# Gate arrays made between the last rows of the routing stage's up pass, in place of a stage of their own

**Profile.** The page is one execution under the profiler, slowest core; times in us unless marked ns, Lnnn a source line. Parts: engine busy times, 40 slices in busy tenths (PEclk is TensorE's granted clock), DMA queues, the critical chain, the costliest instruction groups (busy, mean ns, idle before and its releaser), DMA issues. The chain is left out here.

```text
span 4225.7 us, 70360 instructions
## 1 busy us (share of the span) xinstructions
PE 3761.1 (89%) x26360; PEld 3661.6 (87%) x26360; DVE 2382.4 (56%) x3018; ACT 1321.3 (31%) x1375; POOL 2015.0 (48%) x1034
## 2 busy tenths in 40 slices
PE   6999966579978989999955999999999999999993
PEld 6999945359878888989955999999999999999993
DVE  5222145520125666600096788887877888878874
ACT  3111034311124555554322332323233223232321
POOL 1000033214435777778865455555554555555541
PEclk8999967669989999999987999999999999999996
DMA  4222011323213555555515788887777888788776
GB/s 162 103 102 94 22 58 36 81 79 124 96 70 136 180 179 179 179 188 202 192 81 202 282 312 312 303 319 301 296 295 293 315 303 314 301 303 317 300 275 204
DMA packets 256324, 854.85 MB, mean 202 GB/s; under 512 B 26848, under 2 KB 109600, under 8 KB 182786
## 3 DMA queue, kind: packets, MB, share of 16 engines
q1 hardware_dynamic: 183422, 542.41, 35.9%
q0 software_dynamic: 49504, 288.04, 17.3%
q10 hardware_dynamic: 23332, 23.56, 1.6%
HBM read 788.61 MB, written 65.25 MB: 202 GB/s over the span
## 5 line engine op out<-in xcount | busy, mean ns | idle before, releaser
L1893 POOL DMA_INDIRECT fetched<-in_v,at x256 | 503.1, 1965 | 544.7 <-DVE total L2015 483.4
L2015 DVE SCALAR_TENSOR_TENSOR total<-fetched,coef_s,total 128x2048 f32<-128x2048 f32 x256 | 601.8, 2351 | 262.5 <-DMA fetched<-in_v,at 188.0
L2083 PE MATMUL bank<-coef_hi,act_hi 128*128 128x320 f32 x2048 | 638.8, 312 | 29.7 <-DVE coef_lo L2002 15.0
L108 PE MATMUL bank<-act_hi,u_hi 128*128 128x320 f32 x2048 | 631.0, 308 | 23.3 <-DVE u_lo L1987 23.3
L2083 PE MATMUL bank<-coef_lo,act_hi 128*128 128x320 f32 x2048 | 636.0, 311 | 0.0
L2083 PE MATMUL bank<-coef_hi,act_lo 128*128 128x320 f32 x2048 | 635.7, 310 | 0.0
L108 PE MATMUL bank<-act_lo,u_hi 128*128 128x320 f32 x2048 | 631.0, 308 | 0.0
L108 PE MATMUL bank<-act_hi,u_lo 128*128 128x320 f32 x2048 | 630.9, 308 | 0.0
L1897 POOL DMA_INDIRECT hot_s<-hot_scratch,at x256 | 431.3, 1685 | 311.6 <-DVE coef_s L2008 233.0
L1504 POOL TENSOR_TENSOR first_lo<-first_raw,first_hi 128x1024 fp32r<-128x1024 f32 x128 | 322.9, 2530 | 199.2 <-ACT first_hi L1464 199.2
L2083 PEld LDWEIGHTS bank<-coef_hi,act_hi 128*128 128x128 f32 x2048 | 387.8, 189 | 33.9 <-issue 17.7
(11 more groups left out here) (375 smaller groups left out, 8964.2 us busy)
## 6 DMA issues: line engine op xcount, KB each, us to landing
raw_u<-in_u_t SPq DMA_DIRECT2D x128, 1024.0 KB, 7.5
raw_v<-in_v SPq DMA_DIRECT2D x128, 1024.0 KB
first_raw<-in_u_t SPq DMA_DIRECT2D x64, 1024.0 KB, 4.8
rt_raw<-in_u_t SPq DMA_DIRECT2D x64, 1024.0 KB, 4.8
gates_scratch<-ga_out SPq DMA_DIRECT2D x5, 4096.0 KB, 11.2
gates<-gates_scratch SPq DMA_DIRECT2D x64, 320.0 KB, 6.3
proj_raw<-in_w_in SPq DMA_DIRECT2D x7, 2496.0 KB, 9.4
mh_raw<-in_w_out SPq DMA_DIRECT2D x16, 1024.0 KB, 4.9
```

Of the source, the lines that this page charges most:

```text
L108: last = pe.matmul(out, stationary(a, k), moving(b, k), start=(k == 0 and n == 0), stop=(k == KC - 1 and n == len(PASSES) - 1))
L1893: pool.indirect_dma_start(fetched[:, k % 2, :], None, c.d.v, bass.IndirectOffsetOnAxis(ap=at[:, s, k:k + 1], axis=0)).then_inc(fetched_her ...
L2015: dve.scalar_tensor_tensor(out=total[:, :], in0=fetched[:, k % 2, :], scalar=coef_s[:, k:k + 1], in1=total[:, :], op0=ALU.mult, op1=ALU.ad ...
L2083: last = pe.matmul(c.bank[:, 4 + m, 0:DENSE], v_chunk(a, q % 2, r, m), coef[z][:, r, :], start=(r == 0 and n == 0), stop=(r == ROWS - 1 an ...
```

**Timings so far.**

| | us |
|---|---|
| median of three runs | 4229.57 (4229.19 to 4229.65) |
| the profiled execution | 4227.37 |
| its span | 4225.7 |
| routing stage, first product to last | 1296.6 to 2115.0 |
| stage of the gate arrays, first product to the issue of its last store | 2125.2 to 2283.3 |
| experts, first product | 2305.4 |

**Computes.**

```python
def block(xt):
    q = (xt @ w_q).reshape(TB, PEER_HEADS, 2, PEER_HALF)
    s = jnp.einsum('thpd,hpnd->thpn', q, sub_keys).astype(jnp.float32)
    sv, si = lax.top_k(s, K)
    cand = sv[:, :, 0, :, None] + sv[:, :, 1, None, :]
    cand_idx = si[:, :, 0, :, None] * PEER_N_KEYS + si[:, :, 1, None, :]
    best, pos = lax.top_k(cand.reshape(TB, PEER_HEADS, K * K), K)
    idx = jnp.take_along_axis(cand_idx.reshape(TB, PEER_HEADS, K * K), pos, axis=-1)
    gate = jax.nn.softmax(best, axis=-1).reshape(TB, PEER_HEADS * K)
    idx = idx.reshape(TB, PEER_HEADS * K)
    u_e = u[idx]
    v_e = v[idx]
    act = jax.nn.gelu(jnp.einsum('td,ted->te', xt, u_e).astype(jnp.float32), approximate=False)
    coef = (gate * act).astype(xt.dtype)
    return jnp.einsum('te,ted->td', coef, v_e)
```

**Patch.**

`gate_arrays` is gone. The routing stage takes 60 of its 128 rows last, in five groups of 12, and in each group the first eight rows are each followed by one step of eight tokens' gate arrays. One ranked tile now has 12 rows beside it instead of 16, and there are 8 early rows instead of 12. In the last 60 rows VectorE makes the remainders that GpSimd made, and one of the two comparisons, eight tokens at once; GpSimd makes the other, one token at a time with the gate multiplied in, by a `tensor_scalar` of two operations with a number per partition. The loops of the rows before are unrolled four times instead of twice. The two slots of weights now live through to the experts stage, and the routing stage also loads, rounds and splits the first two rows for it. The query, the keys, the scores and the pairs of the ranking share one tensor, which is reused as the single slot for a group's arrays (there were two).

```diff
@@ -1351,10 +1350,17 @@
 DENSE = TOKENS - SPARSE
 SPARSE_TILES = SPARSE // P
 ROUTE_TILES = (0, P, 2 * P, 3 * P, TOKENS - P)
-EARLY_ROWS = 12
-TILE_ROWS = 16
+EARLY_ROWS = 8
+TILE_ROWS = 12
 FETCH = 8
 BATCHES = SEL // FETCH
+GROUP = 64
+GROUPS = DENSE // GROUP
+STEP = 8
+GROUP_STEPS = GROUP // STEP
+GROUP_ROWS = 12
+LATE = EARLY_ROWS + TILES * TILE_ROWS
+FIRST_ROWS = 2
...
-def route(nc, c, slot0):
+def route(nc, c, raw, u):
 
     ctx, sb, sem = stage(nc)
     HP = 2 * PHEADS
     with ctx:
-        query = sb("rt_query", [P, PHEADS, P])
-        keys = sb("rt_keys", [P, PHEADS, N_KEYS])
-        score = sb("rt_score", [P, HP, N_KEYS])
+        space = sb("rt_space", [P, N_KEYS * GROUP])
+        out = space[:, :].rearrange("p (i t) -> p i t", t=GROUP)
+        query, keys = (space[:, n * PHEADS * P:(n + 1) * PHEADS * P].rearrange("p (h n) -> p h n", n=P) for n in range(2))
+        score, pair, hit = (space[:, n * HP * P:(n + 1) * HP * P] for n in range(1, 4))
+        score = score.rearrange("p (s n) -> p s n", n=N_KEYS)
+        pair = pair.rearrange("p (h n) -> p h n", h=PHEADS)
+        hits = [x.rearrange("p h (a b) -> p h a b", b=TOPK) for x in (pair, hit.rearrange("p (h n) -> p h n", h=PHEADS))]
+        second = c.query_t[:, :, :].rearrange("p h t -> p (h t)")[:, 0:2 * STEP * N_KEYS].rearrange(
+            "p (s t n) -> p s t n", s=2, t=STEP)
+        first = sb("rt_first", [P, 2, STEP, N_KEYS])
         top = sb("rt_top", [P, HP, TOPK])
...
-        late = EARLY_ROWS + TILES * TILE_ROWS
-
-        def rows(eng, first, end, row):
-
-            with eng.Fori(first // 2, end // 2) as i:
-                for s in range(2):
-                    row(i * 2 + s, s, True)
-
-        def last_rows(eng, row):
-
-            rows(eng, late, N_KEYS - 2, row)
-            for s in range(2):
-                row(N_KEYS - 2 + s, s, False)
-
-        def rows_of(eng, i, row):
+
+        def rows(eng, begin, end, row):
+
+            with eng.Fori(begin // 4, end // 4) as i:
+                for s in range(4):
+                    row(i * 4 + s, s % 2)
+
+        def tile_rows(eng, i, row):
 
             rows(eng, EARLY_ROWS + i * TILE_ROWS, EARLY_ROWS + (i + 1) * TILE_ROWS, row)
+
+        def group_rows(eng, row):
+
+            with eng.Fori(0, GROUPS - 1) as g:
+                for j in range(GROUP_ROWS):
+                    row(g, j, g * GROUP_ROWS + (LATE + j), j % 2, False)
+            for j in range(GROUP_ROWS):
+                row(GROUPS - 1, j, N_KEYS - GROUP_ROWS + j, j % 2, True)
 
         @block.sync
         def _(sp):
-            def load(r, s):
-                sp.wait_ge(u_split, r * 2 + 2)
+            def load(row, r, s):
                 sp.sem_inc(c.held, 1)
-                sp.dma_start(raw[s][:, :, :], c.d.u_t[bass.ds(r, 1)].rearrange("a p k e -> (a p) k e")).then_inc(raw_here[s], 16)
-
-            def row(r, s, more):
-                if more:
-                    load(r + 2, s)
-
-            sp.dma_start(keys[:, :, :], c.d.sub_keys).then_inc(const_here, 16)
+                sp.dma_start(raw[s][:, :, :], c.d.u_t[bass.ds(row, 1)].rearrange("a p k e -> (a p) k e")).then_inc(raw_here[s], 16)
+
+            def row(r, s):
+                sp.wait_ge(u_split_pool, r * 2 + 6)
+                load(r + 2, r + 2, s)
+
+            def group_row(g, j, r, s, last):
+                sp.wait_ge(u_split_dve, r * 2 + (6 - 2 * LATE))
+                if last and j >= GROUP_ROWS - 2:
+                    load(r + 2 - N_KEYS, r + 2, s)
+                else:
+                    load(r + 2, r + 2, s)
+                if j == GROUP_STEPS:
+                    sp.wait_ge(arrays_moved, g * GROUP_STEPS + (GROUP_STEPS + 2))
+                    sp.sem_inc(c.held, 1)
+                    sp.dma_start(c.d.gates[bass.ds(g, 1)].rearrange("a j i t -> (a j) i t"), out).then_inc(gates_stored, 16)
+
+            sp.dma_start(keys, c.d.sub_keys).then_inc(const_here, 16)
             sp.dma_start(rank16[:, :], c.d.rank16).then_inc(const_here, 16)
             sp.dma_start(number[:, :], c.d.number).then_inc(const_here, 16)
-            load(0, 0)
-            load(1, 1)
-            rows(sp, 0, late, row)
-            last_rows(sp, row)
+            load(0, 0, 0)
+            load(1, 1, 1)
+            rows(sp, 0, LATE, row)
+            group_rows(sp, group_row)
             for s in range(2):
                 sp.wait_ge(hot_stored[s], 8 * N_KEYS + 16)
+            sp.wait_ge(gates_stored, 16 * GROUPS + 16)
...
+            def move_arrays(g, q):
+                if q == 0:
+                    act.wait_ge(gates_stored, g * 16 + 16)
+                act.wait_ge(arrayed, g * GROUP_STEPS + (q + 3))
+                act.sem_inc(c.held, 1)
+                b = 2 * (q % 2)
+                act.activation(out[:, :, q * STEP:(q + 1) * STEP],
+                               c.bank[:, b:b + 2, :].rearrange("p b (t i) -> p i (b t)", i=N_KEYS), ACT.Copy).then_inc(arrays_moved, 1)
+
+            def group_row(g, j, r, s, last):
+                if 1 <= j <= GROUP_STEPS:
+                    move_arrays(g, j - 1)
+                row(r, s)
...
-                rows_of(act, i, row)
-            last_rows(act, row)
+                tile_rows(act, i, row)
+            group_rows(act, group_row)
...
-                    pool.tensor_tensor(u[LO][s][at], raw[s][at], u[HI][s][at].bitcast(F32), ALU.subtract).then_inc(u_split, 1)
-
-            def row(r, s, more):
-                if more:
-                    u_lo(r + 2, s)
-
-            u_lo(0, 0)
-            u_lo(1, 1)
-            rows(pool, 0, late, row)
-            last_rows(pool, row)
+                    pool.tensor_tensor(u[LO][s][at], raw[s][at], u[HI][s][at].bitcast(F32), ALU.subtract).then_inc(u_split_pool, 1)
+
+            rows(pool, 0, LATE, u_lo)
+            for n in range(GROUPS * GROUP_STEPS):
+                if n % (P // STEP) == 0:
+                    pool.wait_ge(moved, min(n // (P // STEP) + 1, TILES - SPARSE_TILES))
+                pool.wait_ge(arrayed, n + 1)
+                for t in range(STEP):
+                    at = n * STEP + t
+                    last = pool.tensor_scalar(first[:, n % 2, t, :], number[:, :], c.picks_t[:, 0, at:at + 1], c.picks_t[:, 2, at:at + 1],
+                                              ALU.is_equal, ALU.mult)
+                last.then_inc(first_ready, 1)
...
+            def u_lo(r, s):
+                for h in range(2):
+                    dve.wait_ge(u_rounded, r * 2 + (h + 1))
+                    dve.sem_inc(c.held, 1)
+                    at = slice(None), halves[h], slice(None)
+                    dve.tensor_tensor(u[LO][s][at], raw[s][at], u[HI][s][at].bitcast(F32), ALU.subtract).then_inc(u_split_dve, 1)
+
+            wide = [P, STEP, N_KEYS]
+
+            def group_row(g, j, r, s, last):
+                u_lo(r, s)
+                if j < GROUP_STEPS:
+                    dve.wait_ge(arrayed, g * GROUP_STEPS + (j + 1))
+                    dve.sem_inc(c.held, 1)
+                    dve.tensor_tensor(second[:, j % 2], number[:, :].unsqueeze(1).broadcast_to(wide),
+                                      c.picks_t[:, 1, bass.ds(g * GROUP + j * STEP, STEP)].unsqueeze(2).broadcast_to(wide),
+                                      ALU.is_equal).then_inc(second_ready, 1)
+
+            dve.wait_ge(moved, TILES - SPARSE_TILES)
+            group_rows(dve, group_row)
+            for n in range(FIRST_ROWS):
+                u_lo(N_KEYS + n, n)
...
-            def row(r, s, more):
+            def dots(r, s, split, before):
                 pe.wait_ge(hot_ready, r + 1)
                 for h in range(2):
-                    pe.wait_ge(u_split, r * 2 + (h + 5))
+                    pe.wait_ge(split, r * 2 + (h + 5 - 2 * before))
                     for k in range(KC)[halves[h]]:
                         for n, (a, b) in enumerate(PASSES):
                             last = pe.matmul(c.bank[:, 5 + s, 0:SPARSE], u[a][s][:, k, :], c.act[b][:, k, 0:SPARSE],
                                              start=(k == 0 and n == 0), stop=(k == KC - 1 and n == len(PASSES) - 1))
                     last.then_inc(dotted, 1)
+
+            def row(r, s):
+                dots(r, s, u_split_pool, 0)
+
+            def group_row(g, j, r, s, final):
+                dots(r, s, u_split_dve, LATE)
+                if j < GROUP_STEPS:
+                    pe.wait_ge(second_ready, g * GROUP_STEPS + (j + 1))
+                    pe.wait_ge(first_ready, g * GROUP_STEPS + (j + 1))
+                    pe.wait_ge(arrays_moved, g * GROUP_STEPS + (j + 1))
+                    for t in range(STEP):
+                        last = pe.matmul(c.bank[:, j % 2 * 2 + t // 4, t % 4 * P:(t % 4 + 1) * P], second[:, j % 2, t, :], first[:, j % 2, t, :],
+                                         start=True, stop=True)
+                    last.then_inc(arrayed, 1)
...
-                rows_of(pe, i, row)
+                tile_rows(pe, i, row)
```

(105 more changed lines are left out.)

4 lines of the change are left out of this document (removed).

**Outcome.** Run time went down by 2.6%.

The changed kernel took 4117.44 us (median of four runs, 4114.48 to 4117.81), against 4229.38 us for the kernel before on the same chip: a ratio of 0.9743, with a 95% interval of 0.9731 to 0.9756, or 112 us less. The profiled executions have spans of 4225.7 and 4112.8 us, 112.9 us apart.

What follows compares the result with a forecast made beforehand. TensorE's rows and array steps were taken to set the pace: 1757 - 8 + 423 + 4 + 22 + 12 = 2210 for the experts' first product, 95 us earlier, so 4229.6 - 95 = 4135 us, range 4105 to 4180.

Steps and rivals of the forecast that it cites:

- this cause: Between the last routing products and first expert products: the 190.4 us stage is dropped, 81 us of steps added between rows.
- 6.37 us a row: Routing rows with the ranking beside them: pace from 753 products in 100 us, used to place row 68 at 1757.
- 8 us off for longer loops: First 68 rows: loops of four halve the table loads, while shorter tiles may make ScalarE wait; 8 us off.
- 342 us for the 60 rows: Last 60 routing rows: they otherwise keep their pace of 5.70 us a row, 60 x 5.70.
- 40 x 2.02 = 81 us for the arrays: Between the last 60 rows: TensorE gets 40 steps of eight tokens at 2.02 us, 81 us.
- 22 us for the stores: Last 60 rows: five stores of 11.2 us, queued ahead of a row's load, hold TensorE 4 to 5 us each.
- its rival: GpSimd's eight small operations a step at 2.49 us each: 797 us instead of 423, kernel about 4509 us; slower: 0.04.
- does not limit the rows: Last 60 rows: splits go from GpSimd (two of 2.49 us a row) to VectorE (2.28 us a row) without limiting.
- 4 us for VectorE's taking over the splits: Handover at the last 60 rows: 4 us added, since VectorE splits only after the last picks.
- 12 us for the ending of the stage: Between the last routing row and the experts' first product: 12 us added for the teardown.
- the forecast's 95 us: Experts' first product comes 95 us earlier, at 2210; nearly all reaches the end, as the loop behind is unchanged.

**Why the prediction was right, and what it missed.**

**The main cause.** The kernel is 112 us faster mainly because the making of the gate arrays, which had a stretch of 190.4 us to itself between the last routing row and the first expert row, now costs 90.0 us between the last 60 rows. Of the 112.9 us between the two profiled spans 98.0 lie there, 2.0 ahead of it and 12.9 behind it. With the arrays alone taken out of the changed kernel those rows took 362.2 us instead of 452.2, and the kernel 100 us less. The old stretch was long not for its products but since a step came only every 3.97 us, at the pace of the comparisons, and since 10.2 us ahead of it and 23.3 us behind it were a teardown and first loads. A window over the old steps (length, busy us and instructions of TensorE, its weight loads, VectorE, ScalarE and GpSimd, granted clock, DMA share, GB/s):

```profile
2125.00:2283.00 158.00, 97.09 (x640) 89.29 (x640) 153.23 (x78) 40.80 (x40) 102.50 (x40) 0.86 0.25 106
```

VectorE, with its two comparisons a step, is busy for 153 of the 158 us, and TensorE for 97. The granted clock of 0.86 says that TensorE spent part of the stage at the lower of its two levels, 1.2 instead of 2.4 GHz, after it had idled; between the rows the same products cost about 69 us. The comparisons now run while TensorE works on rows, and the ending of the stage costs 4.5 us. The forecast named this cause, and the experts' first product came at 2205.4 where it had 2210.

**Where row 68 begins.** The forecast counted back from the end at 6.37 us a row, got 1757, and took 8 us off for longer loops: 1749. It was 1748.7, but by two errors that cancel, which is luck. The old kernel was already there at 1750.7, because its rows beside the ranking came every 6.5 us. Rows 0 to 67 took 445.0 us against 447.7. With the loops unrolled twice again they took 458.0 us in the trace, so the loops of four save 13 us there (that whole kernel took 7 us more), and by the difference the shorter tiles (12 rows beside a ranked tile instead of 16) cost about 10 of them; that cost was not isolated.

**Rows and arrays.** The forecast had 342 us for the 60 rows and 40 x 2.02 = 81 us for the arrays; with its 22 us for the stores that makes 445 us, and the stretch took 452.2. The rows were about right: without arrays they took 362.2 us, or 346.5 without the 15.7 us of waits behind the stores. The array term was too small and wrongly made up: it was 90.0 us and not 81. A step costs TensorE 1.73 us and not 2.02, as its first products follow the row's last without a gap, 69.2 us in all, and then 20.8 us of waits come on top which the forecast did not have. These are waits for GpSimd, named by no releaser in the trace. Given four slots for its comparisons instead of two, the waits fell to 5.7 us and the kernel took 21 us less, 14.5 of them in these rows. GpSimd needs 0.79 us for one of its eight small operations, 6.3 us a step, and would have kept up with a step every 7.44 us; but beside VectorE's splits and comparisons a small operation took up to 2.97 us and 1.10 on average, and the pace went to 8.9 us. The forecast compared the wide splits of the two engines, never asked what eight small operations would be beside VectorE, and put them only into its rival, at 2.49 us each, which would have made 4509 us.

**The splits on VectorE.** The forecast held that moving the splits from GpSimd to VectorE does not limit the rows, and it doesn't: with the arrays taken out, undisturbed rows came every 5.65 us with VectorE's splits, and before every 5.76 us with GpSimd's, once the ranking was over. With the jobs swapped, so that GpSimd splits and VectorE makes both comparisons, the kernel was 19 us faster still, of which about 8 us lie in places that this edit touches. The gain is in the work under the rows, whichever engine does which part.

**The stores.** 22 us were forecast, 4 to 5 us for each, and the reason given was their place ahead of a row's load in one queue. The size was 13.1 us, and the reason was wrong: with the stores on ScalarE's queue the same waits came (9.3 us behind the first four, against 9.1; the fifth moved to the experts' first product, which waited 4.0 us longer). A store of 4 MB takes 12.2 us to land, and the two loads of rows beside it take 10 to 16 us instead of 4.9, whichever engine issued the store. This agrees with the Trainium skill, DMA: Bandwidth & Descriptors, "Issuing engines are not separate DMA queues", which says that transfers started by different engines run on the same 16 DMA engines and interleave.

**Handover and teardown.** The forecast had 4 us for VectorE's taking over the splits only after the last picks, and 12 us for the ending of the stage; they took 2.3 and 4.5. The 10.20 us of the kernel before held the next stage's own load of its numbers, its first comparisons and its first multiplication as well, and now the first two expert rows are split ahead. Made to load and split them itself, the experts stage had its first product 9.2 us later against the end of the rows (13.63 us instead of 4.47). The 7.5 us that the ending took less than forecast and the 8.9 us that the stores did make up for the waits ahead of the arrays, so that the experts' first product came within 5 us of the forecast. That closeness is partly luck.

**The loop behind.** The forecast let nearly all of the gain reach the end, since it assumed that the unchanged loop behind would take the same time. It took 11.4 us less from its first product to its last, and 1.5 us more came off the rest, which is most of the distance from the forecast's 95 us to 112. TensorE's waits in the loop proper, from 2345 to 4155 us before:

```profile
PE bank L2083 <- DVE act_lo L1991: 14.6, 5, 4.8
PE bank L2083 <- DVE coef_lo L2002: 13.4, 9, 5.7
```

and from 2246 to 4044 us after:

```profile
PE bank L2051 <- DVE act_lo L1959: 10.8, 4, 6.9
PE bank L2051 <- DVE coef_lo L1970: 10.2, 6, 5.3
```

These are 28.0 and 21.0 us for the same instructions. The granted clock falls for a moment at some of them: within the loop it stood at the lower level for 27 us before and for 20 us after. The same loop (coefficients' products, first to last) took 1809.7 us before, 1797.8 after, and 1792 to 1806 us in the profiled executions of six variants, none of which changed the loop's work: 1804 with only the stores on another queue, 1794 with only the loops of two. The waits are short ones for late data and move from execution to execution. Whether the change as such shortens the loop stays open; a forecast to better than 10 us of this kernel's total can't be had from rows ahead of it. So the total fell 17 us below the forecast mostly (12.9 us) by something that the forecast didn't cover.

**What to carry to other kernels.**

A stage whose engines wait on each other costs its whole length; put under a stage that TensorE bounds, it costs TensorE's own share plus whatever the helping engines can't keep up with (69 and 21 us here). The old stage's busy time, 97 us of 190 here, overstates that share where the granted clock was low for part of it. So ask of each helper not only whether its work fits into the row's time but what it does beside the others, and give it slots enough to work ahead where some rows have no such work: two more slots gave 15 of the 20.8 us back. A load of a function table that stands behind the wait for data is on the path even on an engine that is often idle: ScalarE was busy for 254 of 442 us in the kernel with loops of two.

**What the runs showed of the hardware.**

- GpSimd's `tensor_scalar` of 128 elements per partition takes 0.79 us against 2.4 us for a subtraction of 1024: an eighth of the elements for a third of the time. That this is a fixed cost is an inference from two different operations; no run varied the size of one. One that meets VectorE's subtraction or comparison of two tensors (1.22 us each) lasts until shortly after VectorE is done: up to 2.97 us with two in a row. It goes the other way too: in the kernel with the jobs swapped VectorE's `tensor_scalar` of 128 elements takes 0.34 us, and up to 2.60 us when it meets GpSimd's split of 2.4 us. The Trainium skill, SBUF — State Buffer, "Who interferes with whom", states this as an exclusive lock that whoever starts first keeps for the whole instruction, taken by a VectorE instruction with two SBUF inputs or one in a two-port mode; that the other engine waits for the whole instruction agrees in both directions with these traces. Who started first does not always decide in them: the operation of 2.97 us, which began at 1847.63, waited for VectorE instructions that by the profile began at 1847.74 and 1848.88. By that rule the swapped jobs don't avoid the lock, but the small operations are then short ones on VectorE.
- A wait of 2 to 3 us can cost TensorE more than itself. In the kernel with four slots the row that had waited took 7.3 us instead of 5.76 in three of the first four groups, and in the changed kernel in one of four. A window around the first of these waits, in the kernel with four slots, has a granted clock of 0.98:

```profile
1830.00:1915.00 85.00, 81.86 (x689) 81.66 (x688) 38.96 (x32) 36.56 (x44) 78.62 (x71) 0.98 0.57 207
```

and in the changed kernel, where TensorE also paused for up to 1.4 us ahead of its steps, 1.00:

```profile
1830.00:1915.00 85.00, 79.02 (x675) 78.14 (x675) 39.09 (x32) 36.55 (x44) 67.37 (x64) 1.00 0.55 203
```

For part of the row that had waited, from 1835.3 to 1838.7 us, the granted clock was 0.50, the lower level, 1.2 instead of 2.4 GHz. So some of what the four slots gained ahead of the steps (15.1 us of waits) was given back here: the rows took 14.5 us less.
